# Joining the P V blocks of a windowed-attention kernel in pairs, in two PSUM banks

**Profiler page.** The page is one execution under the profiler, slowest core; times in us unless marked ns, Lnnn a source line. Parts: engine busy times, 40 slices in busy tenths (PEclk is TensorE's granted clock), DMA queues, the critical chain, the costliest instruction groups (busy, mean ns, idle before and its releaser), DMA issues.

```text
span 3349.8 us, 58459 instructions; the slowest of 8 cores (3331.9 to 3349.8 us)
## 1 busy us (share of the span) xinstructions
PE 3239.7 (97%) x16124; PEld 1491.6 (45%) x16448; DVE 2279.6 (68%) x5133; ACT 1961.5 (59%) x4371; POOL 908.3 (27%) x908
## 2 busy tenths in 40 slices
PE   5999999999999999999999999999999999999997
PEld 2444444444444444444444444444444444444443
DVE  3565776766777667776667766677766677776667
ACT  3565556665656655656655566566566556566553
POOL 1222242322322223311233212332213322223243
PEclk9999999999999999999999999999999999999998
DMA  9877856655666557566675565765567755567553
GB/s 197 193 214 150 239 171 200 208 183 177 204 187 214 172 174 220 185 187 183 192 228 184 176 189 170 233 214 165 178 188 208 211 165 181 173 220 217 165 161 112
DMA packets 329690, 635.54 MB, mean 190 GB/s; under 512 B 243360, under 2 KB 243872, under 8 KB 273952
## 3 DMA queue, kind: packets, MB, share of 16 engines
q1 hardware_dynamic: 324336, 602.74, 58.6%
q0 software_dynamic: 4320, 28.58, 5.3%
q10 hardware_dynamic: 720, 0.46, 0.1%
HBM read 540.74 MB, written 61.87 MB: 180 GB/s over the span
## 4 chain that ended last, share of the span: by engine, by line
PE 76%; DMA 6%; ACT 6%; DVE 5%; issue 4%; POOL 3%; DVEq 0%; SPq 0%; ACTq 0%; POOLq 0%
PE ps L464 39%; PE ps L518 13%; PE ps L614 11%; PE ps L537 6%; DMA PT<-Pq 5%; POOL Pq L1350 2%; ACT Pq L774 2%; PE ps L563 2%; PE ps L587 1%; PE ps L504 1%; DVE PT L1067 1%; ACT tRa L877 1%; PE ps L550 1%; ACT xT L739 1%; ACT L774 1%
## 5 line engine op out<-in xcount | busy, mean ns | idle before, releaser
L464 PE MATMUL ps<-xT,ring 128*128 128x512 bf16 x7804 | 1829.9, 379 | 28.3 <-ACT tRa L877 7.7
L464 PEld LDWEIGHTS ps<-xT,ring 128*128 128x128 bf16 x8016 | 773.9, 98 | 942.7 <-issue 54.1
L1350 POOL TENSOR_TENSOR Pq<-Pq,rcp 128x512 bf16<-128x512 bf16 x256 | 261.6, 1043 | 1355.3 <-DVE rcp L1047 1355.3
L774 ACT ACTIVATE Pq<-ps,nmx 128x128 bf16<-128x128 f32 x1024 | 372.7, 378 | 214.4 <-DVE nmx L1025 213.7
L518 PE MATMUL ps<-ring,tRb 128*128 128x512 bf16 x1953 | 432.8, 379 | 4.7 <-DVE tRb L1090 1.4
L518 PEld LDWEIGHTS ps<-ring,tRb 128*128 128x128 bf16 x2016 | 195.8, 98 | 232.4 <-issue 2.2
L1022 DVE TENSOR_REDUCE nmx<-ps 128x2 f32<-128x256 f32 x512 | 217.7, 425 | 53.9 <-DVE ps L1018 1.4
L1305 POOL TENSOR_TENSOR xres<-xres,gb 128x512 f32<-128x512 f32 x144 | 179.4, 1274 | 228.9 <-DVE tRb L1090 228.9
L614 PE MATMUL ps<-gbT,ring 128*128 128x512 bf16 x1019 | 234.1, 380 | 1.1 <-issue 0.5
L716 ACT ACTIVATE ps<-gb 128x512 f32<-128x512 f32 x256 | 147.0, 594 | 139.6 <-DVE tRa L1087 124.3
L1018 DVE COPY_PREDICATED ps<-upper,ps 128x256 f32<-128x256 uint16 x496 | 208.9, 421 | 22.6 <-PE ps L563 21.5
(11 more groups left out here) (137 smaller groups left out, 3924.9 us busy)
## 6 DMA issues: line engine op xcount, KB each, us to landing
ring<-ws SPq DMA_DIRECT2D x376, 1024.0 KB, 6.2
xres<-x SPq DMA_DIRECT2D x64, 512.0 KB, 10.4
y<-xres SPq DMA_DIRECT2D x60, 512.0 KB, 5.3
stg<-x SPq DMA_DIRECT2D x56, 512.0 KB, 5.5
ring<-wpk POOLq DMA_DIRECT2D x18, 1024.0 KB, 12.2
ws<-ring SPq DMA_DIRECT2D x18, 1024.0 KB, 12.8
ring<-ws SPq DMA_DIRECT2D x29, 512.0 KB, 3.7
gb<-wpk POOLq DMA_DIRECT2D x3, 1024.0 KB, 9.0
```

Of the source, the lines that this page charges most:

```text
L464: i = e.matmul(ps[b][:], sl[:, kc, col * 128:(col + 1) * 128], xT[:, kc, :], start=kc == 0, stop=kc == 7)
L774: e.activation(out=Pq[:, q, hk * 4 + c, :], in_=o[:, hk, 1, :], func=AF.Exp, scale=0.125, bias=nmx[:, q, i:i + 1], accum_out=den[:, q, i:i ...
L1350: e.tensor_tensor(out=p, in0=p, in1=r.unsqueeze(2).to_broadcast([128, 4, 128]), op=ALU.mult).then_inc(pn_ev.sem)
```

**Old kernel.**

| what | value |
|---|---|
| time, median of 3 runs | 3367.15 us (3363.33 to 3786.63) |
| profiled execution, its own time | 3351.33 us |
| its span on the slowest core | 3349.8 us (all cores 3331.9 to 3349.8 us) |
| TensorE matmul busy | 3239.7 us (97%) |
| VectorE busy | 2279.6 us (68%) |
| ScalarE busy | 1961.5 us (59%) |
| GpSimd busy | 908.3 us (27%) |
| mean granted TensorE clock, by core | 0.995 to 0.997 |
| chain that ended last | PE 76%, DMA 6%, ACT 6%, DVE 5%, issue 4%, POOL 3% |

**Reference program.**

```python
h = einsum('bsd,dc->bsc', x, w_in[l]) + b_in[l]
q, k, v, g_a, u_b, v_b, g_b, r_a, r_b = _split_cols(h)
y_a = _swa_sinks(q, k, v, sinks[l]) * silu(g_a)      # softmax over a 256-key band, then P V
y_b = _chunked_sgu(gelu(u_b), gelu(v_b), ...) * silu(g_b)
merged = (sigmoid(r_a) * einsum('bsc,cd->bsd', y_a, p_a[l])
          + sigmoid(r_b) * einsum('bsc,cd->bsd', y_b, p_b[l]))
out = einsum('bsd,de->bse', merged, w_out[l]) + b_out[l]
x = _layernorm(ALPHA * x + out, ln_g[l], ln_b[l])
```

**Patch.** From stage 4 on, P V of blocks 0 and 1 is issued together at route tile 13 (before: at tiles 9 and 13), and that of blocks 2 and 3 together behind the second q tile (before: block 2 after the fourth P_B tile, block 3 behind the second q tile). The odd block of each pair takes a bank of the score pool "S2" (banks 3, 4, 5, 7) instead of bank 6. The products with gate A move with the blocks, and the mask of block 2 is issued one place later, behind the second P_B tile (16) instead of at route tile 15. The number of instructions of each kind stays as it is.

```diff
     def attn_at(s, i):
-        o = 0 if s < EARLY else 1
-        pv = [j for j in range(4) if 4 * j + 8 + o == i]
-        turn = [j for j in range(4) if 4 * j + 6 + o == i]
+        if s < EARLY:
+            pv = [j for j in range(4) if 4 * j + 8 == i]
+            turn = [j for j in range(4) if 4 * j + 6 == i]
+        else:
+            pv = [0, 1] if i == 13 else []
+            turn = [j for j in range(4) if (7, 11, 16, 19)[j] == i]
...
+    def last_blocks(s):
+
+        return (3,) if s < EARLY else (2, 3)
...
         def pv(s, j):
             l = stages[s][1]
-            b, freed = banks.take("O", ("pv", s, j), pvx_ev(s, j))
+            odd = s >= EARLY and j % 2 == 1
+            b, freed = banks.take("S2" if odd else "O", ("pv", s, j), pvx_ev(s, j))
...
             if here == last_pv(s):
-                pv(s, 3)
+                for j in last_blocks(s):
+                    pv(s, j)
...
             if here == last_pv(s):
-                weigh(s, 3)
+                for j in last_blocks(s):
+                    weigh(s, j)
```

**Estimate beforehand.** TensorE, busy 97% of the span, was taken as the bound. Joined visits save 28 x 2 x 0.22 = 12 us; a fifth off for steps waiting on other engines leaves 10 us, giving 3357 us, range 3338 to 3373.

**After the run.** About level: a run takes 0.33% more time than it did.

The change made the kernel slightly slower: the ratio of its time to that of the kernel before is 1.0033, 95% interval 1.0018 to 1.0048. It took 3373.9 to 3380.2 us against 3363.3 to 3370.4 us; the median of all nine executions, 3548.14 us, is not used, since it contains slow executions, in which the cores of one die or of both had a clearly lower clock. The profiled execution took 3373.87 us with a span of 3372.3 us on core 7. Cores 4 to 7 had a granted clock of 0.986 to 0.991 in it, cores 0 to 3 had 0.996 to 0.997, and these spanned 3335.5 to 3351.1 us.

The account below looks back on a forecast made before the run.

Parts of the forecast that it names:

- What a joined visit saves: P V blocks on TensorE: each joined pair saves 0.22 us of shape switching, 12 us over 28 stages.
- the list of what the change adds: Whole kernel: the change alters no work; the only price set against the saving is VectorE's at the second q tile.
- The slack named for VectorE at the second q tile: Before P_A: 0.52 us of slack plus 0.43 us from the longer P V visit just fits a second 0.69 us product.
- the slow case: Second block saves nothing and P_A waits 0.69 us in each of 28 changed stages: 19 us, giving 3386 us.
- the transposes late for TensorE: PT's buffers come free at step 13 instead of 9, before block three's probabilities are ready; transposes should not be late.
- the blocks' separate banks: Joined P V visits: separate banks let the second block start before VectorE has read the first; no size of its own.

**Why the prediction was wrong.**

The prediction was 3357 us, 10 us (0.3%) faster; measured was 0.3% slower. The main cause is the mask of block 2, which the change moves by one place to where it runs beside a GpSimd operation: with that mask alone put back, the mean span of the cores at full clock was 16.3 us lower than with the change, and 8.8 us lower than before.

1. **What a joined visit saves was right.** The prediction read 0.22 us for going into and out of the 64-wide matmul shape, paid once instead of twice per pair. After the change two blocks cost 1.08 us in one visit against 1.30 us in two, so 28 x 2 x 0.22 = 12 us were saved on TensorE; in a trace of the changed kernel (core 0) all 55 joined visits between projections took this 1.08 us. With block 2's mask moved off GpSimd's division, the kernel with joined visits took 0.9950 times the kernel before (0.9935 to 0.9964). The Trainium skill, "TensorEngine Tiling (Array Packing)", Key Properties, says that a change of tiling mode drains TensorE. The trace agrees in so far as each visit costs 0.22 us beyond what its matmuls stream.

2. **The step that failed is the list of what the change adds.** The prediction said that the change alters no work and looked for VectorE's price only at the second q tile. The diff also moves block 2's mask one place, from route tile 15 to behind the second P_B tile, and the prediction gave that move no term: what it would cost VectorE was put at nothing. It is the main cause of the slowdown. In the new place the mask runs beside GpSimd's division of block 3's probabilities (2.04 us), and its two halves take 2.37 us instead of 1.49 us. Over the kernel the masks grow from 155.0 to 178.8 us, 24 us in 28 stages. VectorE is then late with the P_B merges, and TensorE waits 22 us for them.

3. **The runs that show it.** With only the mask put back at tile 15, the masks took 155.1 us, the wait in P_B was 3.2 us, and the mean span of the cores whose die had its full clock (0.993 or more) fell from 3350.3 to 3334.0 us; the kernel before had 3342.8 us. With only the mask moved one place later, where the division has just ended, it took 1.50 us and the span fell to 3327.8 us, though VectorE idles as long at the softmax step and the mask still interrupts the merges. So running beside the division is what costs, not a place in P_B as such: 22.5 us between those two places, about the 24 us by which the masks are stretched. (The later place also lets two more merges go first; but by the rows the 0.88 us of stretch alone match the 0.89 us that P_B loses in a stage.) That GpSimd's division stretches the mask is read from the overlap in time, and that is complete: of the 224 halves of the mask on core 0, the 28 that overlap a division took 1.21 to 1.57 us, the other 196 took 0.68 to 0.70 us. The P_B merges, with one operand in PSUM, are not stretched: beside the division four take 2.48 us, behind it six take 3.66 us, about 0.60 us for each. The Trainium skill, "SBUF — State Buffer", section "SBUF: two separate sides", says that VectorE and GpSimd share one port pair, held exclusively for a whole instruction, and that a VectorE operation with two SBUF inputs competes for it with a GpSimd operation that reads SBUF. The mask is such an operation, and the trace agrees, with one half at up to 1.57 us where the usual is 0.69 us.

4. **Not the banks.** With seven banks instead of five for P_B, the wait there vanished, waits at P V (7.8 us, 5.4 us more) and P_A (7.0 us, 5.8 us more) came in its place, and the mean span was 3353.9 us against 3350.3 us. So VectorE's lateness reaches TensorE by other ways too. An older wait of 6.9 us came back as well, so the banks' own price is not shown exactly.

5. **The slack named for VectorE at the second q tile was read well.** The prediction found that a second product with gate A just fits ahead of P_A. TensorE's wait there was 0.9 us before and 1.2 us after in all, and the slow case forecast for it, a whole product's wait in each stage, did not come. Nor were the transposes late for TensorE, as the prediction said: its wait at P V for the mask was 4.5 us before and 2.4 us after.

6. **Not the clock.** In the first measurement cores 4 to 7 of the changed kernel had 0.986 to 0.991 of full clock, which might have explained it. On another occasion both kernels had 0.994 or more on all cores, and the change still cost 0.27% (0.15 to 0.39%). Both kernels were quicker then: 3356.5 to 3364.7 us with the change, which lies in the predicted range, against 3346.5 to 3354.9 us. The direction was wrong all the same.

7. **The account.** This is a sum from the rows of one stage and the lists of waits. Saved: 12 us of visits and 7 us of a wait of the gating matmuls for ScalarE's gate B (that it went with the new rotation of the banks is inferred: it came back when only P_B's pool was widened). Lost: 28 x 0.89 = 25 us in P_B, whose 32 matmuls took 7.80 us in the stage that was read where 6.91 us would do. That gives 6 us slower, where 7.5 us were measured. Without the loss it gives 19 us faster, or 17 us with 2 us more of wait ahead of P_A; with the mask one place later 15.9 us were measured. Open are why the mask back at tile 15 gains 6 us less than the mask one place later (a wait for the route tiles' tanh is 8.7 us there and 3.5 us with the later place), and whether the blocks' separate banks were needed, which was not tried.

**What to carry to other kernels.**

When a change moves several instructions of several engines, give every one of them a term, also the one that moves by a single place: look up in the timeline what each other engine does at the new time, GpSimd included. An engine that is 68% busy on average may have no room in one stage, and an elementwise operation may take over twice as long beside another engine's (here up to 1.57 us instead of 0.69 us). When a joined or moved group saves less than its rows promise, compare the mean duration of every group before and after; a group with the same count and a longer mean (here 692 to 798 ns) points at the culprit.

**What the runs showed of the hardware that was not expected.**

- A VectorE multiplication of two SBUF operands, 128x1024 bf16, takes 0.69 us alone and up to 1.57 us when it overlaps a GpSimd multiplication, while merges with a PSUM operand keep their pace. The mask's line in the changed kernel, core 0 (durations in ns as min/median/max, first and last start in us):

```profile
L1077 DVE TENSOR_TENSOR PT<-PT,tri x224: 677/693/1566, 535.9 to 3300.8; 128x1024 bf16<-128x1024 bf16 x112
```

- It works the other way too: GpSimd's copy of `kpad` behind the division takes 0.40 us before the change and up to 0.86 us beside the mask (POOL, core 0, after and then before):

```profile
1063.30 0.86 POOL L1371 COPY kpad<-kpad 128x256 bf16<-128x256 bf16 x1
```

```profile
1063.62 0.40 POOL L1359 COPY kpad<-kpad 128x256 bf16<-128x256 bf16 x1
```

- A wait of 7 us (gating matmuls for gate B) left the kernel with the change, and came back when only P_B's pool of banks was widened from five to seven. Which bank a tile draws from a rotating pool can thus decide on waits of other matmuls; that the same made it leave is inferred.
